# Second-matrix products and loads of expert 30 laid into the middle of the first matrix of expert 31

### What is the reference?

```python
def expert(args):                       # run for each block of tokens of each expert
    xe, e = args
    gu = xe @ w_gu[e] + b_gu[e]         # first matrix: 1024 x 2048, f32
    gate, up = jnp.split(gu, 2, axis=-1)
    gate = jnp.minimum(gate, 7.0)
    up = jnp.clip(up, -7.0, 7.0)
    glu = gate * jax.nn.sigmoid(1.702 * gate)
    return ((up + 1.0) * glu) @ w_dn[e] + b_dn[e]   # second matrix: 1024 x 1024, f32
...
y = jnp.zeros_like(x).at[tok_sorted].add(yb[dest] * p_sorted[:, None])   # top 4 experts of each token
...
y_prompt = rms_norm(xp, norm_final)     # 256 tokens
y_sample = rms_norm(xs, norm_final)     # 8 tokens
```

### Which lines change?

Only the last pair of experts is touched. On the queue, the four pieces of expert 30's second matrix are issued between chunks 3 and 4 of expert 31's first matrix, and not behind all eight and the biases. On TensorE, the second product of expert 30 runs after chunk 3 of expert 31's first matrix (bank 4 is apart from banks 2 and 3, where that accumulates), behind a wait for the four additions of the earlier result. Expert 31's own second product, and all other experts, are as before.

```diff
--- before.py
+++ after.py
@@ -548,8 +548,12 @@
                         v, e = sp.snap(q * NE + e2 * 2 + (u + 20)), sp.snap(e2 * 2 + (u + 20))
                         load_gate_up(sp.snap(v + 1), sp.snap(e + 1))
                         load_down(v, e, u)
-                load_gate_up(v0 + (NE - 1), NE - 1)
+                for j in range(4):
+                    up_chunk(v0 + (NE - 1), NE - 1, j)
                 load_down(v0 + (NE - 2), NE - 2, 0)
+                for j in range(4, KD):
+                    up_chunk(v0 + (NE - 1), NE - 1, j)
+                expert_biases(v0 + (NE - 1), NE - 1)
                 load_down(v0 + (NE - 1), NE - 1, 1)
             for a in range(2):
                 sp.wait_ge(*after("y_ready", a + 1))
@@ -1869,18 +1873,19 @@
                                  6: lambda: (pe.wait_ge(S("bd_added"), q4 + 4), gather(g0 + 1, v0))})
                 transpose_tokens(g0 + 1)
 
-                def expert(v, g, home, turns):
+                def expert(v, g, home, turns, down_between=False):
                     transpose_act(v)
                     gate_up(v + 1, g + 1,
-                            {1: lambda: spread(v), 5: lambda: (pe.wait_ge(S("y_added"), v * 4 + 4), transpose_choice(v)),
+                            {1: lambda: spread(v), 3: lambda: (pe.wait_ge(S("y_added"), v * 4 + 4), down(v, home, turns)) if down_between else None, 5: lambda: (pe.wait_ge(S("y_added"), v * 4 + 4), transpose_choice(v)),
                              6: lambda: gather(g + 2, v + 1)})
                     transpose_tokens(g + 2)
-                    down(v, home, turns)
+                    if not down_between:
+                        down(v, home, turns)
 
                 with pe.Fori(0, NE // 2 - 1) as e2:
                     for u in range(2):
                         expert(pe.snap(q * NE + e2 * 2 + u), pe.snap(q * (NE + 1) + e2 * 2 + u), u, pe.snap(q * (NE // 2) + e2 + 1))
-                expert(pe.snap(q * NE + (NE - 2)), pe.snap(q * (NE + 1) + (NE - 2)), 0, pe.snap(q * (NE // 2) + NE // 2))
+                expert(pe.snap(q * NE + (NE - 2)), pe.snap(q * (NE + 1) + (NE - 2)), 0, pe.snap(q * (NE // 2) + NE // 2), True)
                 last_v = v0 + (NE - 1)
                 transpose_act(last_v)
                 spread(last_v)
```

### What does the profiler show before the change?

One profiled execution on the slowest core, in us unless ns is written; L12 is line 12 of the kernel. 1 busy time (PEld: TensorE's weight loads), 2 busy tenths in 40 slices (PEclk: granted clock), 3 DMA queues, 4 the chain that ended last, 5 costly groups with the idle time before them and its releaser, 6 DMA issues.

```text
span 1561.0 us, 23928 instructions
## 1 busy us (share of the span) xinstructions
PE 1477.4 (95%) x8804; PEld 726.7 (47%) x8804; DVE 523.0 (34%) x1134; ACT 248.3 (16%) x531; POOL 138.7 (9%) x247
## 2 busy tenths in 40 slices
PE   6999999999999798999999999999999999999997
PEld 5666766676887582333333333333333333333333
DVE  1196866523543222222222222221212222222223
ACT  3123554301012021011010010011001011001002
POOL 5200441320311200000000000000000000000000
PEclk9999999999999997999999999999999999999999
DMA  9544554564123647999999999999999999999994
GB/s 277 178 170 160 159 163 144 188 159 139 56 77 129 189 190 305 364 418 417 416 418 419 415 418 419 417 417 419 418 415 421 416 418 419 417 417 419 418 415 160
DMA packets 113485, 483.70 MB, mean 310 GB/s; under 512 B 16037, under 2 KB 20749, under 8 KB 80648
## 3 DMA queue, kind: packets, MB, share of 16 engines
q1 hardware_dynamic: 97744, 450.58, 72.2%
q0 software_dynamic: 9664, 27.24, 5.9%
q10 hardware_dynamic: 6016, 5.07, 1.1%
HBM read 478.86 MB, written 4.08 MB: 309 GB/s over the span
## 4 chain that ended last, share of the span: by engine, by line
PE 60%; DMA 19%; SPq 13%; DVE 3%; issue 2%; ACT 1%; POOL 0%; ACTq 0%; DVEq 0%; POOLq 0%
PE bank L1096 56%; DMA arena<-in_w_gate_up_dram 15%; SPq L497 6%; SPq L480 5%; PE bank L1099 4%; DMA arena<-in_w_down_dram 3%; SPq L486 1%; DVE arena L2078 1%; DMA out_dram<-arena 1%; DMA arena<-in_b_down_dram 0%; DVE arena L2070 0%; DMA arena<-in_x_sample_dram 0%; DVE arena L2548 0%; ACT arena L749 0%; DVE arena L2498 0%
## 5 line engine op out<-in xcount | busy, mean ns | idle before, releaser
L1096 PE MATMUL bank<-arena 128*64 128x512 f32 (+11 forms) x7574 | 1352.4, 457 | 61.0 <-DMA arena<-in_w_gate_up_dram 28.0
L1096 PEld LDWEIGHTS bank<-arena 128*64 128x64 f32 (+7 forms) x7574 | 618.8, 151 | 701.5 <-issue 511.9
L2498 DVE TENSOR_TENSOR arena<-arena,bank 128x528 f32<-128x528 f32 x132 | 84.1, 699 | 329.3 <-PE bank L1096 329.3
L1099 PEld LDWEIGHTS bank<-ident,arena 128*128 128x128 f32 (+5 forms) x784 | 86.2, 140 | 111.2 <-issue 92.9
L1099 PE MATMUL bank<-ident,arena 128*128 128x128 f32 (+5 forms) x784 | 125.4, 282 | 11.3 <-POOLq L588 5.8
L1051 ACT ACTIVATE arena<-bank 128x512 f32<-128x512 f32 x33 | 19.7, 597 | 600.0 <-PE bank L1096 600.0
L2484 DVE TENSOR_SCALAR arena<-bank 128x512 f32<-128x512 f32 x32 | 22.1, 692 | 198.2 <-PE bank L1096 198.2
L2479 DVE COPY arena<-bank 128x264 f32<-128x264 f32 x32 | 13.9, 433 | 158.2 <-PE bank L1099 158.2
L1068 ACT ACTIVATE arena<-bank 128x512 f32<-128x512 f32 x32 | 19.1, 598 | 194.8 <-PE bank L1096 194.8
L642 POOL DMA_DIRECT2D arena<-in_cache_k_dram x64 | 34.5, 540 | 51.3 <-issue 50.1
L1096 PE MATMUL bank<-arena,ones 1*64 1x512 f32 (+2 forms) x266 | 36.4, 601 | 0.0
(11 more groups left out here) (334 smaller groups left out, 589.1 us busy)
## 6 DMA issues: line engine op xcount, KB each, us to landing
arena<-in_w_gate_up_dram SPq DMA_DIRECT2D x256, 1024.0 KB, 19.8
arena<-in_w_down_dram SPq DMA_DIRECT2D x128, 1024.0 KB, 23.4
arena<-in_w_in_dram SPq DMA_DIRECT2D x12, 2048.0 KB, 9.2
arena<-in_cache_k_dram POOLq DMA_DIRECT2D x64, 128.0 KB, 2.4
arena<-in_cache_v_dram POOLq DMA_DIRECT2D x40, 128.0 KB, 2.8
arena<-in_w_mem_kv_dram SPq DMA_DIRECT2D x2, 2048.0 KB, 8.1
arena<-in_cache_mem_k_dram POOLq DMA_DIRECT2D x8, 512.0 KB, 6.5
arena<-in_w_branch_dram SPq DMA_DIRECT2D x2, 2048.0 KB, 9.1
```

What stands on the lines that cost most here:

```text
L1096: return pe.matmul(out, lhsT, rhs, start=start, stop=stop, **kw)
L1099: return pe.transpose(out, in_, ident[0:m, 0:m])
L2498: ve.tensor_tensor(at, at, both(SPREAD_AT[c]), ALU.add).then_inc(S("y_added"), 1)
```

### What were the times without the change?

| what | value |
|---|---|
| time, median of 3 (lowest, highest) | 1561.8 us (1561.68, 1562.3) |
| the profiled execution: its time, its span | 1562.65 us, 1561.0 us |
| TensorE busy over the span | 1477.4 us, 95% |
| VectorE, ScalarE busy | 523.0 us (34%), 248.3 us (16%) |
| DMA in the last expert stages (1500 to 1533 us) | 404 to 422 GB/s, share 1.01 to 1.03 |
| DMA at 1533 to 1536, 1536 to 1539, 1539 to 1542, 1542 to 1545 us | 152, 45, 31, 4 GB/s |
| granted TensorE clock, 1500 to 1545 us | 1.00 |
| four transposes of expert 31's activated block, at 1534.78 us | 0.66 us |
| a load of the second matrix, issue to landing, after 1480 us | 23.6 us, median of 9 |

### What was expected?

The weight stream sets the pace at the end, then a serial tail: chunk 7 at 1534.97, activation out 1539.83, expert 31's second product at 1544.1 instead of 1539.06, 5.1 us more. Predicted 1566.9 us, range 1564.6 to 1568.8.

### Did it help?

New time over old: 1.0048, so close to no change.

The changed kernel took 1569.09 us (median of 6, 1566.22 to 1572.05) against 1561.74 us for the kernel before (median of 6, 1559.86 to 1562.85). The ratio is 1.0048, with a 95% interval of 1.0034 to 1.0061: slower by 5.3 to 9.5 us. The median lies 0.3 us above the range of the prediction, which ended at 1568.8 us. The profiled execution took 1568.44 us, its span is 1566.8 us.

What follows compares the result with a forecast made beforehand.

Steps and rivals of the forecast that it cites:

- The landing slots are fixed, and the change only exchanges what they bring.: Last four landings at the end: slots stay, since loads are issued over 15 us ahead; chunks 4 to 7 land last.
- The gather and the bias products now lie behind a late landing.: Between chunks 6 and 7 of expert 31: 4.62 us from start to start, so chunk 7 starts at 1534.97.
- The activation, before hidden under expert 30's second product, is now bare.: Behind chunk 7: clipping and sigmoid, 4.86 us from chunk 7's start, end at 1539.83; hidden before under 5.37 us.
- Chunk 6 starts at 1530.35.: Expert 31's first matrix: chunk 6 starts when expert 30's third piece had started before, at 1530.35.
- All that follows the activation keeps its length.: Serial tail: transposes 0.66 us, copy 0.60, 2.99 to expert 31's second product at 1544.1; all later lengths unchanged.
- the forecast 5.1 us: Whole kernel: total predicted loss, from expert 31's second product starting at 1544.1 instead of 1539.06.
- The rival: the slots don't bind, TensorE runs through, and the time stays near 1562.6 us.: From 1514.9: chunks land well before use; second product of expert 31 near 1539.9, 1562.6 us; within 0.2% chance 0.10.

Runs made afterwards that it cites:

- changed, second profile: The changed kernel measured again with no edit, beside the kernel before: 1568.54 us (5 runs), ratio 1.0042; profiled a second time.
- the second set: The unedited changed kernel measured again, together with the kernels with five added products, gather early, and one piece kept behind chunk 7: 1568.54 us against 1561.65 before.

### Why the prediction had the main cost right and its range too low

The changed kernel took 1569.09 us and not the 1566.9 that were forecast, against 1561.74 before. The main cause of the loss: what TensorE ran behind the last landings grew. Before the change the last landing that the transposes of expert 31's activated block had to wait for was a piece of expert 30's second matrix, and only its own product of 1.87 us stood between. After the change it was chunk 7 of expert 31's first matrix. The gather and bias products held that chunk up to 1.7 us past the time at which the last piece had started before (2.2 us past its own landing), and behind it the activation stood bare, 3.05 us until the transposes. The fall of TensorE's clock behind that bare wait, which the forecast did not have, added 1.1 us in one profile and 2.0 in another. With three quarters of expert 30's second product left in the middle, but the gather moved ahead of it and the last piece put back behind chunk 7, the kernel took 1561.1 us beside 1561.3 for the kernel before.

Counted in us from the product of the last piece of expert 29's second matrix, which all kernels share:

| profiled execution | chunk 7 starts | transposes start | transposes to the end of expert 31's second product | span ends |
|---|---|---|---|---|
| before | 22.06 | 32.33 | 11.29 | 58.55 |
| changed | 32.17 | 37.09 | 12.37 | 64.40 |
| changed, second profile | 32.18 | 37.10 | 13.34 | 65.37 |
| changed, five products added in the wait | 32.30 | 38.96 | 11.24 | 65.17 |
| changed, two products added in the wait | 32.20 | 37.13 | 11.32 | 63.44 |
| changed, gather and biases moved behind chunk 3 | 30.38 | 35.31 | 12.17 | 62.43 |
| changed, one piece of expert 30 kept behind chunk 7 | 29.67 | 34.59 | 11.30 | 60.88 |
| changed, with both of these | 27.98 | 32.90 | 11.30 | 59.21 |

The changed kernel's 5.85 us (64.40 less 58.55) come out as 1.71 for chunk 7's start (32.17 against 30.46, where expert 30's last piece started before), 3.05 for the activation (1536.44, where chunk 7's products give way, to 1539.49), and 1.08 for the longer way from the transposes to the end of expert 31's second product (12.37 against 11.29).

Point by point:

- *The landing slots are fixed, and the change only exchanges what they bring.* Right, to within 0.5 us. Chunks 4 and 5, which moved towards the end, were waited for at 1524.99 and 1527.48, 2.5 us apart as the pieces there before. The last two slots came somewhat sooner: chunks 6 and 7 landed at 1529.9 and 1532.4, where the pieces before had landed at 1530.3 and 1532.9, because the biases were now loaded behind chunk 7. With the biases and the gather moved ahead again, chunk 7 started at its landing, 30.38 us on the scale of the table, where the last piece had started at 30.46.
- *The gather and the bias products now lie behind a late landing.* Right: they take 2.9 us (4.61 from chunk 6's start to chunk 7's, less 1.7 of chunk 6), of which 2.2 stood out behind chunk 7's landing at 1532.4. With them moved behind chunk 3, and the loads of the biases too, the transposes came 1.8 us sooner.
- *The activation, before hidden under expert 30's second product, is now bare.* Right. With one piece of that product kept behind chunk 7 the wait of 2.40 us shrank to 0.53, and the kernel took 1564.3 us and not 1568.5. With the gather early as well it took 1561.1 us beside 1561.3 for the kernel before, so whatever else the change costs is under 1.4 us by the interval, and 0.7 in the profile (59.21 against 58.55).
- *Chunk 6 starts at 1530.35.* Off by 0.4 us: it started at 1529.96, just behind its landing at 1529.9. The forecast took the slot of the third piece of expert 30 as it had been (that piece landed at 1530.3), and the loads of the biases no longer stood ahead of it. That row of the kernel before is also a weight load: the third piece's load of weights waited for the transfer, but TensorE's matmuls ran through from 1526.96 to 1532.33 without a gap, and only the fourth piece made them wait.
- *All that follows the activation keeps its length.* This is the step that failed. The forecast gave 4.3 us from the start of the transposes to expert 31's second product (0.66, 0.60 and 2.99 and the gaps between them), at full clock, and it took 5.35. The granted clock fell to 0.50, the lower of its two levels (1.2 of 2.4 GHz), from 1541 to 1544 us, in the spreading products of expert 31's block, which took 3.63 us and not 2.23. TensorE had stood for 2.40 us, worked for 0.66 and stood for 0.88 before it fell. With two meaningless products laid into the first of these waits the clock stayed at 1.00, the 5.35 us became 4.31 and the kernel took 1566.6 us, 5.3 us by the medians over the kernel before beside it (interval 4.1 to 8.3), where the forecast had worked out 5.1. In the profile of that run 4.9 us of the loss are left. So the forecast 5.1 us, less 0.4 for the sooner chunk 6, plus 1.1 for the clock, make the 5.85 us of the profile to within 0.1. That the clock made the rest is read from the profiles; the intervals of the times with and without the added products overlap.

The Trainium skill, page "TensorE: Matmul & The Clock Gate", Part 1, says that the array's clock is throttled by default, at 4 of 8 pulses, that activity releases it, and that one and the same kernel runs a different number of matmuls at the low level at its start from run to run. The trace agrees on the level, 0.50, and here the length of time at it varies as well, near the end of a kernel: from 1541 to 1544 us in one profile of the changed kernel, and from 1540 to past 1546 in the other.

- *The rival: the slots don't bind, TensorE runs through, and the time stays near 1562.6 us.* It fell by the same waits for chunks 4 and 5 at 1524.99 and 1527.48.

The measured median lies 7.4 us over that of the kernel before in the first set of runs, 6.9 in the second. The profiles account for 5.85 and 6.82 of it. The rest of the first, some 1.5 us, is within the scatter of those runs and may be more time at the low clock, which no profile of those runs shows; this part stays open. The profiled execution itself (1568.44 us) and the median of the second set (1568.54 us) lie under 1568.8, where the range ended. So the 0.3 us by which the first median left the range are less than its scatter; less the clock's 1.1 us it would be 1568.0 us, inside the range.

### What carries over to other kernels?

From this one kernel: at the end of a stream of loads, order the pieces by what must still be done after each has landed, and not by what fills TensorE's small waits: the piece with the shortest tail lands last. Here a piece of a plain product had to come behind a chunk that has an activation of 3 us and side work of 2.9 us behind it. When a forecast lays a wait of over 2 us bare on TensorE, add what the clock may cost in the products that follow, and widen the range upward.

### What did the runs show of the hardware?

- After a wait of 2.40 us on TensorE, some 0.7 us of transposes and a wait of 0.9, the granted clock was at or near 0.50 in all three profiles that had this. With the first wait at 0.68, 0.53 or 0.34 us and the rest alike it stayed at 1.00, in one profile each. Neither the transposes nor the second wait was varied, so which of the three counts for how much is open.
- The products that keep the clock up need no use: 1.88 us of them cost nothing, since they fit into the wait; 4.46 us held the transposes up by 1.8.
- A product of 128x128 weights by 512 columns took 0.9 us (five in 4.46), one of 128x64 weights by the same 512 columns 0.44 (sixteen in 7.09). The second kind stands in pairs that fill the two halves of a bank, and here two of them took the time of one of the first.
